# Paged latent-attention cache: seven half-unit page buffers, and a new order of the turning and the value matmuls

## The chip, the cores and the metric

One NeuronCore of one Trainium2 chip runs the whole program. The metric is the device time of one execution in microseconds (us), the median of several runs. TensorE multiplies matrices, VectorE and ScalarE work elementwise, GpSimd issues the indirect gathers here and nothing else, and SyncE issues all other DMAs.

## The reference

The program is one inference step of a decoder trunk with two layers, for 1024 prompt tokens and 8 decode tokens. Only the decode side of the first layer's latent attention is touched. For each of 8 sequences, 64 cache pages of 128 rows are picked through a page table; a row has 256 latent values and 32 rotated key values. Eight query heads attend to all 8192 rows, and the output is a weighted sum of the latent parts:

```python
past = cache_mla[i][page_table].reshape(b_sz, -1, MLA_KV_DIM)      # 8 x 8192 x 288
c_kv, k_pe = kv[..., :256], kv[..., 256:]
s = einsum('bqhc,btc->bhqt', q_lat, c_kv) + einsum('bqhr,btr->bhqt', q_pe, k_pe)
p = softmax(s * (64 + 32) ** -0.5)
lat = einsum('bhqt,btc->bqhc', p, c_kv)
```

## The kernel before

All on-chip data lie in one array of 128 partitions, `arena`; tiles are offsets in it. The program is a row of phases. Each engine ends a phase with `leave` and starts one with `enter`, which waits for TensorE, ScalarE and VectorE. The phases that matter here, with the number that `enter` waits for: the gated output of the other mixer (5), the queries (6, where TensorE goes in on its own wait), the cache rows (7), the prompt's attention (8), the paged decode attention (9), the output projection (11).

**The stage.** The paged attention (`pe_pages`, `act_pages`, `dve_pages`, `pool_pages`) runs 16 units, two for each sequence. A unit is 32 rows of 288 values on each of 128 partitions, 4.72 MB, and arrives by two indirect gathers of 16 rows each (`pool_gather`, L1047). Three buffers `KV[u % 3]` hold whole units; unit u may be fetched once `page_used` says that unit u-3's value matmuls are done.

**Work of a unit.**
- VectorE transposes it 32x32 blockwise in five steps (`turned`, L1167; `KJ` = 2, 2, 2, 2, 1 blocks of 32 columns) into two alternating buffers `KVT`; step n waits (`kt_used`) until the score step before the last has read its buffer.
- TensorE runs five score steps (`score`, L1072), which accumulate over all 288 columns in PSUM banks 0 to 3. The partitions used alternate between units, so that two units' scores can stand beside each other.
- VectorE finds the largest score (`peak`, L1172) once all five steps are done, and writes the negated bias (L1176). ScalarE takes the exponential (L1140). In VectorE's order the search of unit u-1 stands behind the first transpose of unit u and ahead of the second.
- TensorE turns the weights (`turn`, L1081, waits for the exponential), ScalarE copies them out of PSUM (L1146), TensorE multiplies them with the pages (`values`, L1092), and ScalarE copies the result (L1148).

**TensorE's order** is written out by hand. Within unit u it is: score steps one to three, turning of unit u-1, score steps four and five, values of unit u-1 (in the program's count the steps are 0 to 4). Instructions of one engine run in order.

**Around it.** `A_PB` begins the projected tiles; its first 4 x 1032 columns hold the gated output of the other mixer, which the output projection reads as half of its input (`mix_a`). Until now the page buffers started behind them, at `A_TOP`, with the first one at `A_X`, where x lay. SyncE's queue before and behind the stage: states of the gated mixer, page table, the cache rows of the prompt (L828), then behind the last unit the first output weights (L174) and x again (L1766).

Of the kernel before, what the change touches and what calls it, by code (L numbers as in the profile page):

```python
# [23 lines left out]
P = 128  # L24
D, SEQ, DEC = 1024, 1024, 8
T = SEQ + DEC
# [3 lines left out]
QL, KVL, ROPE, NOPE, VH, NH = 384, 256, 32, 64, 64, 8  # L30
KVD = KVL + ROPE
# [6 lines left out]
GP = PAGES // NG  # L38
# [14 lines left out]
A_X = 0  # L53
A_RING = A_X + KD * T
A_CONST = A_RING + 2 * SLOT
# [3 lines left out]
A_PB = A_SW + SW_SIZE  # L59
A_GV = A_PB + N_A * T  # L60
A_TMP = A_GV + (NT + 1) * 512
A_END = 53200
A_TOP = A_PB + 4 * T
A_L = A_CONST + CONST_SIZE

def build(nc, io):
    ctx = ExitStack()
    with ctx:
        arena = ctx.enter_context(nc.sbuf_tensor("arena", [P, A_END], F32))
# [6 lines left out]
        def sem(name):  # L76
            return ctx.enter_context(nc.semaphore(name))

        def at(off, *dims):
            n = int(np.prod(dims))  # L80
            v = arena[:, off:off + n]
            if len(dims) == 2:
                v = v.rearrange("p (a b) -> p a b", a=dims[0])
            elif len(dims) == 3:
                v = v.rearrange("p (a b c) -> p a b c", a=dims[0], b=dims[1])
            return v
# [60 lines left out]
        def enter(eng, k):  # L147

            for e in phase:
                eng.wait_ge(phase[e], k)  # L150
# [460 lines left out]
        def sp_gla_decode_out(sp, k):  # L611
            enter(sp, k)
            for pr in range(2):
                for hh in range(2):
                    sp.dma_start(io["gla_s"][0, :, 2 * pr + hh].rearrange("b k v -> k b v"),
                                 SG[64 * hh:64 * hh + 64, :, pr, :]).then_inc(out_done, 16)
# [394 lines left out]
        SLOTS = 2 * GP  # L1011
        U_SIZE = SLOTS * KVD
        UNITS = 2 * DEC
        KV = [at(q, SLOTS, KVD) for q in (A_X, A_TOP, A_TOP + U_SIZE)]
        KJ = (2, 2, 2, 2, 1)
        KN = len(KJ)
        KVT = [at(U_SIZE + q * SLOTS * 64, SLOTS * 64) for q in range(2)]
        QD4 = at(U_SIZE + 2 * SLOTS * 64, 9, DEC, NH)
        assert U_SIZE + 2 * SLOTS * 64 + 9 * DEC * NH <= A_CONST
# [5 lines left out]
        CW, CM_, CN, CL, CX = (at(o + q * 32, 32) for q in range(5)); o += 160  # L1025
        CWT = at(o, 2, DEC); o += 2 * DEC
        assert o <= A_SW + 3072, o
        OB = [at(A_CONST + 2 * P + SEQ + P, DEC, KVL), at(A_TOP + 2 * U_SIZE, DEC, KVL)]
        assert A_TOP + 2 * U_SIZE + DEC * KVL <= A_END - 4 * T
        CROW = at(A_TOP, 2, P)  # L1030
        SELW, WNX = at(A_TOP + 2 * P, 2, DEC, NH), at(A_TOP + 3 * P, DEC, NH)
        page_in = [sem(f"page_in{q}") for q in range(3)]
        page_used, ptab_in, pidx_ok = sem("page_used"), sem("ptab_in"), sem("pidx_ok")
        kt_in, kt_used, d_mx, d_neg, d_p, pt_ps, pt_cp, d_oc = (
            sem(x) for x in ("kt_in", "kt_used", "d_mx", "d_neg", "d_p", "pt_ps", "pt_cp", "d_oc"))
# [3 lines left out]
            sp.dma_start(ptab, io["ptab"]).then_inc(ptab_in, 16)  # L1039
            sp.dma_start(piece, io["piece"]).then_inc(ptab_in, 16)  # L1040

        def pool_gather(pool, u):

            if u >= 3:
                pool.wait_ge(page_used, u - 2)
            for g in range(2):
                pool.indirect_dma_start(  # L1047
                    KV[u % 3][:, g * GP:(g + 1) * GP, :].rearrange("p t c -> p (t c)"), None, cache_rows,
                    bass.IndirectOffsetOnAxis(ap=pidx[:, u // 2, 2 * (u % 2) + g:2 * (u % 2) + g + 1], axis=0)).then_inc(
                        page_in[u % 3], 16)  # L1050

        cache_rows = io["cache"][0].rearrange("n (q t) c -> (n q) (t c)", t=GP)

# [3 lines left out]
        def pe_pages(pe):  # L1057

            def score(u, ch):
                n = KN * u + ch  # L1060
                pe.wait_ge(kt_in, n + 1)
                if ch == 0 and u >= 2:
                    pe.wait_ge(d_p, u - 1)
                j0 = sum(KJ[:ch])
                kt = KVT[n % 2][:, 0:SLOTS * 32 * KJ[ch]].rearrange("p (t c) -> p t c", t=SLOTS)
                for jj in range(KJ[ch]):
                    j = j0 + jj
                    for g in range(2):
                        r = 64 * (u % 2) + 32 * g
                        for a in range(4):  # L1070
                            q = slice(32 * a, 32 * a + 32)
                            mm = pe.matmul(ps[r:r + NH, a, :], QD4[q, j, u // 2, :],  # L1072
                                           kt[q, g * GP:(g + 1) * GP, jj * 32:jj * 32 + 32], start=(j == 0), stop=(j == 8))
                mm.then_inc(kt_used, 1)

            def turn(u):
                pe.wait_ge(d_p, u + 1)
                if u:
                    pe.wait_ge(pt_cp, u)
                for t in range(GP):  # L1080
                    mm = pe.transpose(ps[:, 4 + t // 8, (t % 8) * 64:(t % 8) * 64 + 64], DP[half(u), t, :],  # L1081
                                      ident[half(u), half(u)])
                mm.then_inc(pt_ps, 1)

            def values(u):
                pe.wait_ge(pt_cp, u + 1)
                if u >= 2:
                    pe.wait_ge(d_oc, u - 1)
                for i in range(GP // 2):
                    for k in range(4):  # L1090
                        t = (k % 2) * (GP // 2) + i
                        mm = pe.matmul(ps[32 * k:32 * k + NH, 6 + u % 2, 0:KVL], PTD_[u % 2][:, t, k // 2, :],  # L1092
                                       KV[u % 3][:, (k // 2) * GP + t, 0:KVL], start=(i == 0), stop=(i == GP // 2 - 1))
                mm.then_inc(page_used, 1)

            for u in range(UNITS):
                score(u, 0)
                score(u, 1)
                score(u, 2)
                if u:  # L1100
                    turn(u - 1)
                score(u, 3)
                score(u, 4)
                if u:
                    values(u - 1)
            turn(UNITS - 1)
            values(UNITS - 1)

            for j in range(9):
                mm = pe.matmul(ps[0:DEC, 0, 0:DEC * NH], newT[0:32, j, :], QD4[0:32, j, :, :], start=(j == 0), stop=(j == 8))  # L1110
            pe.wait_ge(d_oc, UNITS)
            pe.transpose(ps[0:DEC, 1, 0:P], MST, ident[:, :])
            pe.transpose(ps[0:DEC, 1, P:2 * P], LST, ident[:, :]).then_inc(x_ps, 1)
            pe.wait_ge(x_cp, 1)
            for e in range(2):
                mm = pe.transpose(ps[:, 2, e * DEC:(e + 1) * DEC], CROW[0:DEC, e, :], ident[0:DEC, 0:DEC])
            mm.then_inc(x_ps, 1)
            pe.wait_ge(x_cp, 2)
            for hf in range(2):
                pe.matmul(ps[:, 3 + hf, 0:DEC * NH], newrow[0:DEC, hf * P:hf * P + P],  # L1120
                          WNX[0:DEC].rearrange("p b h -> p (b h)"), start=True, stop=False, skip_group_check=True)
                for b in range(DEC):
                    for e in range(2):
                        mm = pe.matmul(ps[:, 3 + hf, b * NH:(b + 1) * NH], OB[e][:, b, hf * P:hf * P + P], SELW[:, e, b, :],
                                       start=False, stop=(b == DEC - 1 and e == 1), skip_group_check=True)
            mm.then_inc(x_ps, 1)
            pe.wait_ge(x_cp, 3)
            for h in range(NH):
                for k in range(2):
                    mm = pe.matmul(ps[64 * (h % 2):64 * (h % 2) + 64, h % 2, (h // 2) * DEC:(h // 2 + 1) * DEC],  # L1130
                                   w_uv[:, k, h * 64:h * 64 + 64], latT[:, k, :, h], start=(k == 0), stop=(k == 1))
            leave("pe", pe, mm)
# [24 lines left out]
        def dve_pages(dve):  # L1157

            def turned(u, ch):
                n = KN * u + ch  # L1160
                if ch == 0:
                    dve.wait_ge(page_in[u % 3], 32 * (u // 3 + 1))
                if n >= 2:
                    dve.wait_ge(kt_used, n - 1)
                j0, w = sum(KJ[:ch]), 32 * KJ[ch]
                kt = KVT[n % 2][:, 0:SLOTS * w].rearrange("p (t c) -> p t c", t=SLOTS)
                dve.transpose(kt, KV[u % 3][:, :, j0 * 32:j0 * 32 + w]).then_inc(kt_in, 1)  # L1167

            def peak(u):
                r, b = half(u), u // 2  # L1170
# [54 lines left out]

        def pool_pages(pool):
            pool.wait_ge(pidx_ok, NG)
            for u in range(UNITS):
                pool_gather(pool, u)
                if u == 0:  # L1230
                    enter(pool, 9)

        def dve_mo_decode(dve):
            for q in range(2):
# [509 lines left out]
        def _(sp):  # L1744
# [14 lines left out]
            sp_gla_states(sp, 4)  # L1759
            sp_pages(sp)  # L1760
            sp_gla_decode_out(sp, 5)
            enter(sp, 7)
            sp_cache_rows(sp)
            sp_first_tiles(sp, io["w_out_a"], 0, KD, lambda u: [(page_used, UNITS)])
            for c in range(NCH):
                sp.dma_start(X[:, :, chunk(c)], io["x"][:, :, chunk(c)]).then_inc(x_in[c], 16)  # L1766
# [34 lines left out]
        def _(pe):  # L1801
# [9 lines left out]
            enter(pe, 10)  # L1811
            leave("pe", pe)
            enter(pe, 11)
            pe_tiles(pe, LB_OUTA, TB_OUTA, 8, KD, mix_a)
            leave("pe", pe)
            enter(pe, 12)
# [263 lines left out]
```

## Time and profile before

| | |
|---|---|
| runs of the kernel | 4210.34, 4210.48, 4214.45 us; median 4210.48 |
| the profiled execution | 4209.84 us |
| its span, first to last instruction | 4207.9 us |
| busy share of the span | PE 91%, VectorE 23%, ScalarE 14%, GpSimd 1% |
| mean granted TensorE clock | 0.928 of full speed |
| moved by DMA | 238.69 MB, 57 GB/s over the span |
| score matmuls of the stage (L1072) | 2304, busy 155.4 us, idle before them 56.7 us, by VectorE's transpose |
| transposes of the stage (L1167) | 80, busy 162.7 us, idle before them 74.9 us, 59.8 of it by the gathers |

A row of the trace is named by the kernel's line (L1072), the engine (PE is TensorE, DVE VectorE, ACT ScalarE, POOL GpSimd, SPq SyncE's queue), the operation and `out<-in`. In brackets behind a row of the timeline stands the idle time of its engine just before it, and what ended it. Neighbouring instructions of a line are merged into a row with their count. Matmuls overlap a little at their ends, so a block's busy time reaches some 0.07 us into the next.

### The profile page before, as it was taken

Reading aid. Unit: us, or ns where it says so; the run is one execution under the profiler, and the core shown is the slowest. Engines: PE = TensorE matmul, PEld = TensorE weight load, DVE = VectorE, ACT = ScalarE, POOL = GpSimd, SP = SyncE. Lnnn points to the kernel's source line nnn. Section 1 sums busy time; section 2 is a strip of 40 time slices with the busy share of each in tenths; the row PEclk is TensorE's granted clock in tenths of the full one; section 3 lists DMA queues with packets and bytes.
Section 4 is the critical chain, followed back from the end, with each engine's and each line's share of the span. In section 5 each row is a group of like instructions: output and inputs, shape, how many; then the busy total and the mean of one; then the engine's idle time right before and its main releaser. Section 6 shows DMA issues by size and latency. Waiting matters only on the chain. (4 is left out here: it accounts for less than half of the span.)

```text
span 4207.9 us, 41598 instructions
## 1 busy us (share of the span) xinstructions
PE 3815.0 (91%) x17695; PEld 2496.0 (59%) x17695; DVE 951.8 (23%) x1531; ACT 573.8 (14%) x1217; POOL 30.4 (1%) x36
## 2 busy tenths in 40 slices
PE   9985689788989999999979899899778999999996
PEld 5664356322656666666646768767525666666663
DVE  0043545676120000000020420502542000000003
ACT  0123223111030000000030110300203000000003
POOL 0000000010000000000000000000000000000000
PEclk9987799999899999999989999799569999999997
DMA  3101100465211111010101001212301101111100
GB/s 121 47 18 22 57 1 1 181 276 220 71 33 38 40 40 40 30 51 28 41 10 60 24 33 40 89 38 90 127 25 38 40 30 40 40 40 41 41 27 40
DMA packets 54110, 238.69 MB, mean 57 GB/s; under 512 B 5120, under 2 KB 16776, under 8 KB 40432
## 3 DMA queue, kind: packets, MB, share of 16 engines
q1 hardware_dynamic: 49392, 161.61, 10.9%
q0 software_dynamic: 4608, 75.50, 4.4%
q8 instruction: 83, 1.36, 0.1%
q14 instruction: 27, 0.22, 0.0%
HBM read 216.99 MB, written 20.10 MB: 56 GB/s over the span
## 5 line engine op out<-in xcount | busy, mean ns | idle before, releaser
L206 PE MATMUL ps<-arena 128*128 128x344 f32 x4512 | 1324.8, 457 | 28.4 <-ACT arena L331 12.3
L379 PE MATMUL ps<-arena 128*128 128x344 f32 x4224 | 1228.3, 454 | 8.6 <-ACT arena L331 8.6
L206 PEld LDWEIGHTS ps<-arena 128*128 128x128 f32 x4512 | 866.0, 192 | 485.6 <-issue 45.9
L379 PEld LDWEIGHTS ps<-arena 128*128 128x128 f32 x4224 | 805.4, 191 | 432.5 <-issue 16.4
L397 DVE TENSOR_TENSOR arena<-arena,ps 128x344 f32 x132 | 67.6, 513 | 1129.2 <-ACT arena L389 1129.2
L250 PE MATMUL ps<-arena 128*128 128x256 f32 (+1 forms) x1152 | 264.9, 392 | 2.1 <-DVE arena L260 2.1
L250 PEld LDWEIGHTS ps<-arena 128*128 128x128 f32 (+1 forms) x1152 | 231.3, 244 | 35.7 <-issue 5.9
L232 DVE SCALAR_TENSOR_TENSOR arena<-arena,ps 128x344 f32 x96 | 49.3, 513 | 738.9 <-PE ps L206 738.9
L389 ACT ACTIVATE arena<-ps 128x344 f32<-128x344 f32 x132 | 60.2, 457 | 1096.6 <-PE ps L379 1096.6
L1072 PE MATMUL ps<-arena 32*8 32x512 f32 x2304 | 155.4, 661 | 56.7 <-DVE arena L1167 56.7
L1167 DVE STREAM_TRANSPOSE arena<-arena 128x2048 f32<-128x2048 f32 (+1 forms) x80 | 162.7, 2074 | 74.9 <-DMA arena<-in_cache,arena 59.8
L337 ACT ACTIVATE arena<-arena 128x2752 f32<-128x2752 f32 x12 | 30.0, 2498 | 871.7 <-DVE arena L317 871.3
L222 DVE COPY arena<-ps 128x344 f32 x57 | 29.5, 517 | 525.9 <-PE ps L206 525.9
L1072 PEld LDWEIGHTS ps<-arena 32*8 32x8 f32 x2304 | 32.7, 89 | 159.3 <-DVE arena L1167 93.3
L1416 ACT ACTIVATE arena<-arena 128x128 f32<-128x128 f32 (+1 forms) x192 | 84.0, 441 | 277.4 <-DVE arena L1442 277.3
L1375 PE MATMUL ps<-arena 128*128 128x128 f32 x280 | 54.6, 345 | 48.4 <-ACT arena L1416 47.9
L1388 PE MATMUL ps<-arena 128*128 128x64 f32 x560 | 91.8, 331 | 0.0
L1388 PEld LDWEIGHTS ps<-arena 128*128 128x128 f32 x560 | 91.6, 253 | 0.0
L879 PE MATMUL ps<-arena 96*128 96x512 f32 (+3 forms) x192 | 77.6, 514 | 1.3 <-DVE arena L966 1.3
L260 DVE COPY arena<-ps 128x256 f32<-128x256 f32 (+1 forms) x72 | 30.4, 423 | 208.7 <-PE ps L250 208.6
L1375 PEld LDWEIGHTS ps<-arena 128*128 128x128 f32 x280 | 39.0, 174 | 60.4 <-ACT arena L1416 59.5
L1364 PE MATMUL ps<-arena 64*128 64x128 f32 x560 | 70.3, 388 | 4.0 <-DVEq L155 4.0
(247 smaller groups left out, 2162.5 us busy)
## 6 DMA issues: line engine op xcount, KB each, us to landing
arena<-in_w_fi SPq DMA_DIRECT2D x44, 1024.0 KB, 4.7
arena<-in_w_fo SPq DMA_DIRECT2D x16, 1408.0 KB, 6.0
arena<-in_w_qk SPq DMA_DIRECT2D x24, 512.0 KB, 3.4
arena<-in_c SPq DMA_DIRECT2D x5, 2048.0 KB, 12.2
arena<-in_x SPq DMA_DIRECT2D x6, 1376.0 KB, 11.9
arena<-in_w_a SPq DMA_DIRECT2D x14, 512.0 KB, 3.5
out_dp<-arena SPq DMA_DIRECT2D x26, 256.0 KB, 2.4
scratch_o<-arena SPq DMA_DIRECT2D x24, 264.0 KB, 2.1
```

What stands on the lines that cost most here:

```text
L206: mm = pe.matmul(ps[:, 3 * u + c, 0:C], w[:, k, :], rhs(k)[:, chunk(c)], start=(k == 0), stop=(k == kt - 1))
L250: mm = pe.matmul(ps[0:m, 6 + n % 2, 0:256], X[:, k, sl], w[:, k, :], start=(k == 0), stop=(k == KD - 1))
L379: mm = pe.matmul(ps[:, 2 * c + g, 0:C], w[:, g, k, :], X[:, k, chunk(c)], start=(k == 0), stop=(k == KD - 1))
L389: act.activation(GATE[c], ps[:, 2 * c, 0:C], ACT.Silu).then_inc(ffn_gate, 1)
L397: dve.tensor_tensor(flat[:, bass.ds(2 * T * i + u * T + c * C, C)], GATE[c], ps[:, 2 * c + 1, 0:C], ALU.mult).then_inc(ffn_free, 1)
L879: mm = pe.matmul(ps[:, 2 * (u % 2) + c // 512, 0:w], QH[0:96, h, i * P:(i + 1) * P], KH[h % 2][0:96, c:c + w], start=True, stop=True)
L1072: mm = pe.matmul(ps[r:r + NH, a, :], QD4[q, j, u // 2, :], kt[q, g * GP:(g + 1) * GP, jj * 32:jj * 32 + 32], start=(j == 0), stop=(j == 8))
L1167: dve.transpose(kt, KV[u % 3][:, :, j0 * 32:j0 * 32 + w]).then_inc(kt_in, 1)
L1364: mm = pe.matmul(ps[:, bank, off + side * P:off + side * P + P], q, QK[r, 4 + h // 2, block_slice(g, kb)], start=True, stop=True)
L1375: mm = pe.transpose(ps[:, 4 + j // 2, (j % 2) * 2 * P + side * P:(j % 2) * 2 * P + side * P + P], DS[u % 2][:, j, side * P:side * P + P], ...
L1388: mm = pe.matmul(ps[:, 6 + u % 2, j * 64:j * 64 + 64], DPT[u % 2][:, j, side * P:side * P + P], VB[:, kb, h * 64:h * 64 + 64], start=(side ...
L1416: act.activation(DS[u % 2][:, j, 0:nk], DS[u % 2][:, j, 0:nk], ACT.Exp, bias=DMX[:, u % 2, j:j + 1], scale=DIL_SCALE, accum_out=OG[blk % 2 ...
```

## The change

**Buffers.** The three buffers give way to a ring of seven places for half units (`RING_AT`): two at `A_X`, five at `A_PB`, which now takes in the gated output's tiles. Half n = 2u or 2u+1 of unit u lies at place n mod 7. Where a unit's halves are neighbours in memory it is transposed as before; otherwise (units 3, 4, 10, 11) each step is two transposes of half width. Half n may be fetched once unit (n-7)//2 is used. The semaphores of arrival are four, by unit.

**Gated output.** It is stored to a scratch tensor in HBM behind `enter(sp, 6)`, and loaded back once unit 13 is used. GpSimd waits for the store before half 2, TensorE for the load before the output projection.

**Order.** The turning of unit u-1 moves from behind the third score step of unit u to behind the first; its value matmuls from behind the fifth to between the fourth and the fifth.

```diff
--- before.py
+++ after.py
@@ -1011,9 +1011,23 @@
         SLOTS = 2 * GP
         U_SIZE = SLOTS * KVD
         UNITS = 2 * DEC
-        KV = [at(q, SLOTS, KVD) for q in (A_X, A_TOP, A_TOP + U_SIZE)]
+        H_SIZE = GP * KVD
+        RING_AT = (A_X, A_X + H_SIZE) + tuple(A_PB + q * H_SIZE for q in (4, 3, 2, 1, 0))
+        NR = len(RING_AT)
+
+        def parts(u):
+            return sorted((RING_AT[n % NR], n) for n in (2 * u, 2 * u + 1))
+
+        def joined(u):
+            (lo, _), (hi, _) = parts(u)
+            return hi == lo + H_SIZE
+
+        def kv_half(u, g):
+            return at(parts(u)[g][0], GP, KVD)
+
         KJ = (2, 2, 2, 2, 1)
         KN = len(KJ)
+        assert RING_AT[(2 * UNITS - 5) % NR] == A_PB and A_PB + H_SIZE >= A_TOP
         KVT = [at(U_SIZE + q * SLOTS * 64, SLOTS * 64) for q in range(2)]
         QD4 = at(U_SIZE + 2 * SLOTS * 64, 9, DEC, NH)
         assert U_SIZE + 2 * SLOTS * 64 + 9 * DEC * NH <= A_CONST
@@ -1025,11 +1039,14 @@
         CW, CM_, CN, CL, CX = (at(o + q * 32, 32) for q in range(5)); o += 160
         CWT = at(o, 2, DEC); o += 2 * DEC
         assert o <= A_SW + 3072, o
-        OB = [at(A_CONST + 2 * P + SEQ + P, DEC, KVL), at(A_TOP + 2 * U_SIZE, DEC, KVL)]
-        assert A_TOP + 2 * U_SIZE + DEC * KVL <= A_END - 4 * T
+        OB = [at(A_CONST + 2 * P + SEQ + P, DEC, KVL), at(A_PB + 5 * H_SIZE, DEC, KVL)]
+        assert A_PB + 5 * H_SIZE + DEC * KVL <= A_END - 4 * T
         CROW = at(A_TOP, 2, P)
         SELW, WNX = at(A_TOP + 2 * P, 2, DEC, NH), at(A_TOP + 3 * P, DEC, NH)
-        page_in = [sem(f"page_in{q}") for q in range(3)]
+        page_in = [sem(f"page_in{q}") for q in range(4)]
+        gla_kept, gla_back = sem("gla_kept"), sem("gla_back")
+        gla_store = scratch["o"][0].rearrange("(p a) w -> p (a w)", p=P)[:, 0:4 * T]
+        GLA_OUT = arena[:, A_PB:A_PB + 4 * T]
         page_used, ptab_in, pidx_ok = sem("page_used"), sem("ptab_in"), sem("pidx_ok")
         kt_in, kt_used, d_mx, d_neg, d_p, pt_ps, pt_cp, d_oc = (
             sem(x) for x in ("kt_in", "kt_used", "d_mx", "d_neg", "d_p", "pt_ps", "pt_cp", "d_oc"))
@@ -1039,15 +1056,16 @@
             sp.dma_start(ptab, io["ptab"]).then_inc(ptab_in, 16)
             sp.dma_start(piece, io["piece"]).then_inc(ptab_in, 16)
 
-        def pool_gather(pool, u):
-
-            if u >= 3:
-                pool.wait_ge(page_used, u - 2)
-            for g in range(2):
-                pool.indirect_dma_start(
-                    KV[u % 3][:, g * GP:(g + 1) * GP, :].rearrange("p t c -> p (t c)"), None, cache_rows,
-                    bass.IndirectOffsetOnAxis(ap=pidx[:, u // 2, 2 * (u % 2) + g:2 * (u % 2) + g + 1], axis=0)).then_inc(
-                        page_in[u % 3], 16)
+        def pool_gather(pool, n):
+
+            u = n // 2
+            g = [q for _, q in parts(u)].index(n)
+            if n >= NR:
+                pool.wait_ge(page_used, (n - NR) // 2 + 1)
+            pool.indirect_dma_start(
+                kv_half(u, g).rearrange("p t c -> p (t c)"), None, cache_rows,
+                bass.IndirectOffsetOnAxis(ap=pidx[:, u // 2, 2 * (u % 2) + g:2 * (u % 2) + g + 1], axis=0)).then_inc(
+                    page_in[u % 4], 16)
 
         cache_rows = io["cache"][0].rearrange("n (q t) c -> (n q) (t c)", t=GP)
 
@@ -1090,19 +1108,19 @@
                     for k in range(4):
                         t = (k % 2) * (GP // 2) + i
                         mm = pe.matmul(ps[32 * k:32 * k + NH, 6 + u % 2, 0:KVL], PTD_[u % 2][:, t, k // 2, :],
-                                       KV[u % 3][:, (k // 2) * GP + t, 0:KVL], start=(i == 0), stop=(i == GP // 2 - 1))
+                                       kv_half(u, k // 2)[:, t, 0:KVL], start=(i == 0), stop=(i == GP // 2 - 1))
                 mm.then_inc(page_used, 1)
 
             for u in range(UNITS):
                 score(u, 0)
+                if u:
+                    turn(u - 1)
                 score(u, 1)
                 score(u, 2)
-                if u:
-                    turn(u - 1)
                 score(u, 3)
-                score(u, 4)
                 if u:
                     values(u - 1)
+                score(u, 4)
             turn(UNITS - 1)
             values(UNITS - 1)
 
@@ -1159,12 +1177,17 @@
             def turned(u, ch):
                 n = KN * u + ch
                 if ch == 0:
-                    dve.wait_ge(page_in[u % 3], 32 * (u // 3 + 1))
+                    dve.wait_ge(page_in[u % 4], 32 * (u // 4 + 1))
                 if n >= 2:
                     dve.wait_ge(kt_used, n - 1)
                 j0, w = sum(KJ[:ch]), 32 * KJ[ch]
                 kt = KVT[n % 2][:, 0:SLOTS * w].rearrange("p (t c) -> p t c", t=SLOTS)
-                dve.transpose(kt, KV[u % 3][:, :, j0 * 32:j0 * 32 + w]).then_inc(kt_in, 1)
+                if joined(u):
+                    dve.transpose(kt, at(parts(u)[0][0], SLOTS, KVD)[:, :, j0 * 32:j0 * 32 + w]).then_inc(kt_in, 1)
+                else:
+                    for g in range(2):
+                        ins = dve.transpose(kt[:, g * GP:(g + 1) * GP, :], kv_half(u, g)[:, :, j0 * 32:j0 * 32 + w])
+                    ins.then_inc(kt_in, 1)
 
             def peak(u):
                 r, b = half(u), u // 2
@@ -1225,10 +1248,11 @@
 
         def pool_pages(pool):
             pool.wait_ge(pidx_ok, NG)
-            for u in range(UNITS):
-                pool_gather(pool, u)
-                if u == 0:
+            for n in range(2 * UNITS):
+                if n == 2:
                     enter(pool, 9)
+                    pool.wait_ge(gla_kept, 16)
+                pool_gather(pool, n)
 
         def dve_mo_decode(dve):
             for q in range(2):
@@ -1759,8 +1783,13 @@
             sp_gla_states(sp, 4)
             sp_pages(sp)
             sp_gla_decode_out(sp, 5)
+            enter(sp, 6)
+            sp.dma_start(gla_store, GLA_OUT).then_inc(gla_kept, 16)
             enter(sp, 7)
             sp_cache_rows(sp)
+            sp.wait_ge(gla_kept, 16)
+            sp.wait_ge(page_used, (2 * UNITS - 5) // 2 + 1)
+            sp.dma_start(GLA_OUT, gla_store).then_inc(gla_back, 16)
             sp_first_tiles(sp, io["w_out_a"], 0, KD, lambda u: [(page_used, UNITS)])
             for c in range(NCH):
                 sp.dma_start(X[:, :, chunk(c)], io["x"][:, :, chunk(c)]).then_inc(x_in[c], 16)
@@ -1811,6 +1840,7 @@
             enter(pe, 10)
             leave("pe", pe)
             enter(pe, 11)
+            pe.wait_ge(gla_back, 16)
             pe_tiles(pe, LB_OUTA, TB_OUTA, 8, KD, mix_a)
             leave("pe", pe)
             enter(pe, 12)
```

## Rows read from the trace of the kernel before

**Rows 1.** Waits from 764 to 1060 us: engine, line waited for, total us, times, longest.
```profile
DVE arena L1167 <- DMA arena<-in_cache,arena: 59.8, 10, 7.6
```

**Rows 2.** Timeline of TensorE: start us, us, engine, line, operation, [idle before, its releaser].
```profile
799.00 2.78 PE L1072 MATMUL ps<-arena 32*8 32x512 f32 x48
...
805.29 1.93 PE L1072 MATMUL ps<-arena 32*8 32x512 f32 x32
...
810.52 1.93 PE L1072 MATMUL ps<-arena 32*8 32x512 f32 x32 [0.26 <-DVE arena L1167]
812.38 1.22 PE L1081 MATMUL ps<-arena 64*128 64x64 f32 x16
813.53 2.78 PE L1072 MATMUL ps<-arena 32*8 32x512 f32 x48
816.24 3.64 PE L1092 MATMUL ps<-arena 128*8 128x256 f32 x64
823.49 3.28 PE L1072 MATMUL ps<-arena 32*8 32x512 f32 x32 [3.61 <-DVE arena L1167]
...
980.69 1.93 PE L1072 MATMUL ps<-arena 32*8 32x512 f32 x32 [1.52 <-DVE arena L1167]
...
1031.59 3.17 PE L1072 MATMUL ps<-arena 32*8 32x512 f32 x32 [3.42 <-DVE arena L1167]
1036.30 4.93 PE L1072 MATMUL ps<-arena 32*8 32x512 f32 x64 [1.54 <-DVE arena L1167]
...
1045.02 3.64 PE L1092 MATMUL ps<-arena 128*8 128x256 f32 x64
1051.23 1.21 PE L1081 MATMUL ps<-arena 64*128 64x64 f32 x16 [2.57 <-ACT arena L1140]
1052.90 5.16 PE L1092 MATMUL ps<-arena 128*8 128x256 f32 x64 [0.46 <-ACT arena L1146]
```

**Rows 3.** Timeline of VectorE, same columns.
```profile
801.11 2.31 DVE L1167 STREAM_TRANSPOSE arena<-arena 128x2048 f32<-128x2048 f32 x1 [1.80 <-PE ps L1072]
803.45 2.29 DVE L1172 TENSOR_REDUCE arena<-ps 64x1 f32<-64x2048 f32 x1
...
805.96 7.84 DVE L1167 STREAM_TRANSPOSE arena<-arena 128x2048 f32<-128x2048 f32 x4
821.12 2.31 DVE L1167 STREAM_TRANSPOSE arena<-arena 128x2048 f32<-128x2048 f32 x1 [7.33 <-DMA arena<-in_cache,arena]
...
1045.19 2.29 DVE L1172 TENSOR_REDUCE arena<-ps 64x1 f32<-64x2048 f32 x1 [2.11 <-PE ps L1072]
```

**Rows 4.** Timeline of GpSimd, same columns: the first gather of a pair.
```profile
805.66 0.94 POOL L1047 DMA_INDIRECT arena<-in_cache,arena  x1 [31.50 <-PE ps L1092]
```

**Rows 5.** Stretches: length, busy us (instructions) of PE, PEld, DVE, ACT, POOL, clock, DMA, GB/s.
```profile
430.00:494.00 64.00, 54.99 (x180) 31.29 (x180) 45.91 (x86) 19.13 (x31) 0.00 (x0) 0.94 0.00 0
857.00:867.00 10.00, 7.45 (x97) 1.45 (x98) 9.93 (x6) 2.06 (x2) 0.00 (x0) 0.83 0.98 415
1051.30:1052.50 1.20, 1.13 (x16) 1.00 (x16) 0.00 (x0) 0.03 (x1) 0.00 (x0) 1.00 0.00 0
1052.70:1056.00 3.30, 3.10 (x32) 1.19 (x36) 0.00 (x0) 0.14 (x1) 0.00 (x0) 0.50 0.02 5
```

**Rows 6.** DMA issues: count, KB each, median us from issue to landing.
```profile
arena<-in_c SPq DMA_DIRECT2D x5, 2048.0 KB, 12.2
```

**Rows 7.** Groups by shape, 764 to 1060 us: count, busy us, mean ns.
```profile
L1167 DVE STREAM_TRANSPOSE arena<-arena 128x1024 f32<-128x1024 f32 x16 | 19.3, 1206 | 0.0
```

**Rows 8.** Timeline of ScalarE, columns as in rows 2.
```profile
805.96 1.96 ACT L1140 ACTIVATE arena<-ps,arena 64x2048 f32<-64x2048 f32 x1 [0.17 <-DVE arena L1176]
...
1049.12 1.96 ACT L1140 ACTIVATE arena<-ps,arena 64x2048 f32<-64x2048 f32 x1
```

**Rows 9.** First line of the page.
```profile
span 4207.9 us, 41598 instructions
```

## The prediction

> **What bounds the kernel now.** I read the page first: TensorE is busy nearly everywhere, so no single engine is the answer, and the change touches one stage only, the decode attention over the paged cache. There I asked who waits for whom, then followed VectorE, TensorE, ScalarE and GpSimd through one unit each. The stage runs 16 units. Its only large wait outside the compute engines is VectorE's for the gathered pages: 59.8 us in 10 waits [rows 1]. Unit 2 shows the pace without it: first score step at 805.29, its last value matmul over at 816.24 + 3.64 = 819.88, so 14.6 us [rows 2]. Unit 3 then starts only at 823.49, because its transpose waited 7.33 us for DMA [rows 2, 3]. This happens in every second unit: from unit 2 (805.29) to unit 15 (1031.59) there are 13 periods in 226.30 us, 17.41 us each [rows 2]. So the stage alternates between a compute-bound unit and a DMA-bound one. A pair of gathers issued at 805.66 was usable at 821.12, 15.5 us later [rows 3, 4], although the queues move 415 GB/s while they run [rows 5], which is 11.4 us for the 4.72 MB of a unit: latency and late release cost the rest.
>
> **The ring.** Seven half-unit buffers replace three whole ones. The second half of unit u may now be fetched once unit u-3's pages are used, its first half once unit u-4's are. I call a unit's time from its first score step. With the unit derived below (16.70 us), unit u-3's values end 0.85 us before unit u-1 begins, and unit u's first transpose is due 12.5 us into unit u-1: 13.4 us of lead. The half issued first needs the 15.5 us of a pair less 5.7 us for the other half's 2.36 MB at 415 GB/s, 9.8 us. It fits with 3.6 us to spare, and the other half has a unit more. I expect VectorE's waits for DMA to vanish except at unit 1, whose pages are asked for at the stage's start as now. A fifth gather in that first burst comes last in its queue and takes nothing from the earlier ones.
>
> **Saving and restoring the gate tiles.** 2064 KB go out and come back. The store is issued while the query stage runs, when the DMA engines moved 0 GB/s for 64 us [rows 5]. The load is issued on SyncE's queue after unit 13 is used, with some 29 us of this stage still to come (0.85 + 16.70 + 11.6, from the sums below); a load of 2048 KB lands in 12.2 us [rows 6]. Behind it on SyncE stand the output weights and the reload of x, which wait for unit 15 anyway. Both cost nothing; uncovered, each would cost up to 12.2 us. The waits that GpSimd gets in front of its third gather, and TensorE in front of the output projection, are met long before.
>
> **Split transposes.** A unit whose halves do not lie side by side (3, 4, 10, 11) takes ten transposes for five. A half-width one takes 1.21 us [rows 7], two 2.41 against 2.31 for the whole [rows 3]: 0.1 us each, one of them on the path of each unit, so some 0.5 us in all (bounds 0 and 2).
>
> **The new order on TensorE.** This is the term that decides. VectorE's search for the largest score of unit u needs all five score steps. Now the value matmuls stand in front of the fifth, and turning, which needs the exponential of those scores, stands right behind the next unit's first step. So between the fifth step and the turning lies a serial chain, and TensorE has one step of 1.86 us to cover it. Step by step, from the end of the fifth step: search starts 0.17 later (unit 15's fifth step is over when the next block starts, at 1045.02, and its search starts at 1045.19) [rows 2, 3]; exponential 2.51 after it (805.96 less 803.45) [rows 3, 8]; turning 2.11 after that (1051.23 less 1049.12) [rows 2, 8]. That is 4.79 us, of which 1.86 are covered: **2.93 us idle in every unit**. Then turning 1.15 (812.38 to 813.53), score step two 1.86 (810.52 to 812.38) [rows 2]. The fourth transpose shares a buffer with the second, so it waits for score step two: 0.25 (799.00 + 1.86 to 801.11) and 2.37 from its start to the score step that it feeds (821.12 to 823.49); step three hides beside it. Then step four 1.86, values 3.57 (3.64 less the overlap), step five 0.85 (2.71 less 1.86) [rows 2, 3]. Sum: 4.79 + 1.15 + 1.86 + 0.25 + 2.37 + 1.86 + 3.57 + 0.85 = **16.70 us** for a unit. In the order of before, the search ran beside the 3.57 us of values and the exponential beside step one, which is why its units need 14.6 us. The change removes 3.6 us of DMA wait in every second unit and adds 2.1 us to each.
>
> **Sum without the clock.** 13 x (16.70 - 17.41) = -9.2. Unit 1 starts with its pages as now, but gets the turning in front of its second step while the clock is low: +0.7, an estimate. Split transposes +0.5. The end: now 26.5 us from unit 15's start to the last value matmul (1031.59 to 1058.06); then 16.70 + 4.79 + 1.15 + 0.52 + 5.16 = 28.3, with turning, its copy (1052.38 to 1052.90) and values at their lengths of now [rows 2]: +1.9. Total -6.1 us.
>
> **The clock.** TensorE idles 2.93 us in each unit. The rows on either side: an idle 1.52 us left the clock at full speed (the step behind it took 1.93) [rows 2]. [...] In unit 15, behind idle 3.42 us, step one took 3.17 and steps two and three together 4.93 (3.79 at full clock): +2.4 in all [rows 2]. All seven units with a DMA wait show a slow first step; they are in the 17.41 already. [...] One row is not a law, and the periods' lengths shift the idle time against whatever the chip looks at, so I take a fall in 9 of 13 units, at 2.0 us (between 1.52 and 2.4): +18. Ends: none, and 13 x 2.4 = +31. Net: -6.1 + 18 = **+11.9 us**. The profiled execution took 4209.84 us (span 4207.9 [rows 9] and 1.9 around it), 0.6 below the median of the runs, 4210.48. Added to that median: 4222.4.
>
> [...]
>
> **Rivals.** (1) The clock holds in most units (0 to 4 falls): -6 to +2, 4204 to 4212. [...] 22%. (2) The chain is shorter than I read it, and a unit takes the 14.6 us of now: 13 x (14.6 - 17.41) = -36.5, so some 4175. Against it: each wait stands in the program and none has other work on TensorE in front. 8%. (3) The slow side of the same mechanism: the clock stays down through several stretches, as behind a stalled unit, in nearly every unit: beyond +25, 4236 and more. For it: idle time inside a slow stretch kept it slow in unit 15, where two steps still ran slow 5 us later. 5%. (4) The ring does not feed: the halves arrive late after all and every second unit waits its 3.6 us on top: +23 more, 4235 or above. Against it: 3.6 us of slack. 3%.
>
> **How the numbers follow.** The forecast (5 to 13 falls, so +1.4 at 1.5 us each to +25; 4212 to 4235) has 62%. A measurement of this kernel can tell about 0.2%, 8.4 us, from no change. Slower by over that: 44 of the forecast's 62, and rivals 3 and 4: 52%. Within it: the forecast's lower part, 18, and most of rival 1, 16: 34%. Faster: rival 2 and the rest of rival 1, 14%. The range must take in rival 1 to hold 8 in 10: 4202 to 4234.
>
> **What would show it.** Right: VectorE's waits for DMA fall from 59.8 us to under 12 (unit 1 alone); a new wait of TensorE's turning (L1081's successor) for ScalarE, some 15 times 2.9 us; VectorE's search waits for TensorE; periods of 16.7 us where the clock holds, 18 to 19 where it falls; the granted clock at 0.50 between 857 and 1020 more often than now. Wrong: periods of 14.6 us (then the search does not wait for step five), or DMA waits that stay. If the clock never falls, the chain was right and only that term was wrong. Nothing outside 764 to 1060 us should move by more than 1 us.

## The result and the profile after

The changed kernel takes 4240.67 us (median of 5 runs, 4229.81 to 4241.59); the kernel before, in the runs beside it, 4210.48 us (4206.31 to 4214.45). The ratio is 1.0064, 95% interval 1.0050 to 1.0079: **30 us slower**. The forecast was 4222.4, range 4202 to 4234. The direction was right; the size was missed, and the time lies outside the range.

The profiled execution took 4241.59 us. Its page, the span first, then the groups of the score steps (now L1090), of the whole-width transposes (now L1186; those of half width are L1189) and of the turning (now L1099):

```profile
span 4239.7 us, 41624 instructions
...
L1090 PE MATMUL ps<-arena 32*8 32x512 f32 x2304 | 151.7, 689 | 19.7 <-DVE arena L1186 17.1
...
L1186 DVE STREAM_TRANSPOSE arena<-arena 128x2048 f32<-128x2048 f32 (+1 forms) x60 | 122.9, 2079 | 48.1 <-PE ps L1090 42.8
...
L1099 PE MATMUL ps<-arena 64*128 64x64 f32 x256 | 29.2, 298 | 56.2 <-ACT arena L1158 56.2
```

The waits of the stage, 764 to 1100 us (who waited for whom, total us, times, longest):

```profile
PE ps L1099 <- ACT arena L1158: 56.2, 16, 4.7
...
DVE arena L1195 <- PE ps L1090: 35.9, 15, 5.5
...
DVE arena L1186 <- DMA arena<-in_cache,arena: 4.8, 1, 4.8
```

The wait for DMA that was 59.8 us in 10 waits [rows 1] is down to 4.8 in one, at unit 1. The ring does what it is for. In its place stand 56.2 us in which TensorE's turning waits for ScalarE's exponential, which was idle time only once before [rows 2], and 35.9 us in which VectorE's search (now L1195) waits for the fifth score step.

TensorE's timeline, two units and the end (start us, us, engine, line, operation, [idle before, its releaser]):

```profile
805.15 2.17 PE L1090 MATMUL ps<-arena 32*8 32x512 f32 x48
810.94 1.97 PE L1099 MATMUL ps<-arena 64*128 64x64 f32 x16 [3.62 <-ACT arena L1158]
812.84 5.72 PE L1090 MATMUL ps<-arena 32*8 32x512 f32 x64
818.93 1.93 PE L1090 MATMUL ps<-arena 32*8 32x512 f32 x32 [0.38 <-DVE arena L1186]
820.79 3.64 PE L1110 MATMUL ps<-arena 128*8 128x256 f32 x64
824.36 2.17 PE L1090 MATMUL ps<-arena 32*8 32x512 f32 x48
830.15 1.56 PE L1099 MATMUL ps<-arena 64*128 64x64 f32 x16 [3.61 <-ACT arena L1158]
831.63 4.86 PE L1090 MATMUL ps<-arena 32*8 32x512 f32 x64
...
1049.83 2.17 PE L1090 MATMUL ps<-arena 32*8 32x512 f32 x48
...
1068.14 1.07 PE L1090 MATMUL ps<-arena 32*8 32x512 f32 x16
1073.94 1.96 PE L1099 MATMUL ps<-arena 64*128 64x64 f32 x16 [4.73 <-ACT arena L1158]
1076.37 5.37 PE L1110 MATMUL ps<-arena 128*8 128x256 f32 x64 [0.46 <-ACT arena L1164]
```

VectorE's, same columns, in the first of these units: the search, the last two transposes, and the first one of the next unit:

```profile
806.32 2.29 DVE L1195 TENSOR_REDUCE arena<-ps 64x1 f32<-64x2048 f32 x1 [2.19 <-PE ps L1090]
...
816.57 3.44 DVE L1186 STREAM_TRANSPOSE arena<-arena 128x2048 f32<-128x2048 f32 x2 [3.23 <-PE ps L1090]
821.04 2.37 DVE L1189 STREAM_TRANSPOSE arena<-arena 128x1024 f32<-128x1024 f32 x2 [1.03 <-PE ps L1090]
```

I now count a unit's period from one fifth score step to the next (the fifth step is the first 16 of the 48 matmuls in a row `x48`, the next unit's first step the other 32). At 805.15 the fifth step of unit 1 and the first of unit 2 begin. The search starts at 806.32, the turning at 810.94, with 3.62 us of idle ahead. The same block of the next unit begins at 824.36, so 19.21 us after; the next period takes 18.40, and the two lengths alternate. From 805.15 to 1049.83 there are 13 periods of 18.82 us on average, where before they were 17.41 [rows 2].

The clock in three stretches of unit 2 (length, then busy us of PE, PEld, DVE, ACT, POOL, granted clock, DMA share, GB/s):

```profile
805.20:807.30 2.10, 2.10 (x51) 0.55 (x48) 0.98 (x1) 0.37 (x1) 1.48 (x2) 1.00 0.40 88
807.40:810.90 3.50, 0.00 (x0) 0.00 (x0) 3.44 (x3) 2.05 (x2) 0.30 (x1) 0.91 0.79 327
811.00:814.50 3.50, 3.50 (x32) 2.04 (x40) 2.33 (x2) 0.37 (x1) 0.00 (x0) 0.50 0.99 427
```

Through the idle 3.5 us it is still up most of the time, 0.91; then, with TensorE busy in all of the 3.5 us that follow, it is 0.50. The turning takes 1.97 us for 1.22, and steps two and three 5.72; at full clock two steps in a row take 3.64, as the filler's rows show below. In every second unit, as at 830.15, the fall comes a little later (1.56 and 4.86 us; from 826.60 to 830.10 us the clock is 1.00, from 830.20 to 833.70 it is 0.58). Step four is back at full clock in every unit (1.93).

**Where the 31.8 us of span went** (4207.9 before, 4239.7 now). The stage's last value matmul ends at 1081.74 (1076.37 + 5.37) and ended at 1058.06: 23.7 us. Of these, the 13 periods between the end of unit 2's first step (807.22, now 807.32) and of unit 15's (1034.76, now 1052.00) make 17.1, the end behind it (23.3, now 29.7) 6.4, and unit 2's first step ends 0.1 later (rounded figures). The other 8.1 us are in stages that the change does not touch. Nearly all of it lies in the dilated attention of the second layer, from its first to its last matmul, in the same columns, for the kernel before:

```profile
2372.70:3011.40 638.70, 579.08 (x2808) 470.67 (x2808) 181.19 (x318) 112.46 (x455) 0.00 (x0) 0.87 0.15 54
```

and for the changed one:

```profile
2396.50:3042.00 645.50, 586.14 (x2807) 477.60 (x2808) 181.43 (x318) 112.41 (x455) 0.00 (x0) 0.86 0.15 54
```

638.7 us became 645.5, which is 6.8 of the 8.1, with the clock at 0.86 for 0.87. I come back to it.

### The profile page after: what moved, and what is told of

It is laid out like the page before. It is cut to its first block and busy times, and to the rows that moved or that the text cites. A ratio compares the mean times of both kernels' runs of the same rounds, so it can differ in the third digit from the quotient of the medians.

```text
span 4239.7 us, 41624 instructions
## 1 busy us (share of the span) xinstructions
PE 3831.4 (90%) x17695; PEld 2512.5 (59%) x17695; DVE 954.0 (23%) x1551; ACT 573.7 (14%) x1217; POOL 30.4 (1%) x36
## 5 line engine op out<-in xcount | busy, mean ns | idle before, releaser
L1090 PE MATMUL ps<-arena 32*8 32x512 f32 x2304 | 151.7, 689 | 19.7 <-DVE arena L1186 17.1
L1186 DVE STREAM_TRANSPOSE arena<-arena 128x2048 f32<-128x2048 f32 (+1 forms) x60 | 122.9, 2079 | 48.1 <-PE ps L1090 42.8
L1090 PEld LDWEIGHTS ps<-arena 32*8 32x8 f32 x2304 | 33.0, 92 | 117.3 <-issue 81.8
L1099 PE MATMUL ps<-arena 64*128 64x64 f32 x256 | 29.2, 298 | 56.2 <-ACT arena L1158 56.2
```

Source lines behind the costliest of these rows:

```text
L1090: mm = pe.matmul(ps[r:r + NH, a, :], QD4[q, j, u // 2, :], kt[q, g * GP:(g + 1) * GP, jj * 32:jj * 32 + 32], start=(j == 0), stop=(j == 8))
L1186: dve.transpose(kt, at(parts(u)[0][0], SLOTS, KVD)[:, :, j0 * 32:j0 * 32 + w]).then_inc(kt_in, 1)
```

## Experiments

**One part each.** The change has two parts that can be separated, the ring (with its store, load and split transposes) and the order on TensorE, and the order has two moves. Four kernels take them apart.

The ring with the order of before:

```diff
                 score(u, 0)
-                if u:
-                    turn(u - 1)
                 score(u, 1)
                 score(u, 2)
+                if u:
+                    turn(u - 1)
                 score(u, 3)
+                score(u, 4)
                 if u:
                     values(u - 1)
-                score(u, 4)
```

> The changed buffers (ring of seven, store and load of the gated output, split transposes) with TensorE's order of before: turning behind the third score step, values behind the fifth. My theory (the order costs, the ring pays): the DMA waits are gone and the value matmuls cover the search again, so a unit takes 14.6 us, as the undisturbed units of before: 13 x (14.6 - 17.4) = -36.5, some 4174 us, with VectorE's DMA wait only at unit 1 (under 6 us). Rival (the ring itself costs, by later gathers, by the extra 4.2 MB or by the split transposes): 4210 or more. A middle value, 4190 to 4200, would say that the half-unit lead does not suffice for every unit in this order, since the pages are released 0.85 us later.

Measured: **4175.87 us** (4 runs, 4173.88 to 4179.91), with 4213.45 for the kernel before beside it; ratio 0.9915, interval 0.9899 to 0.9932. Its TensorE timeline for one unit:

```profile
864.07 1.93 PE L1090 MATMUL ps<-arena 32*8 32x512 f32 x32
867.11 1.93 PE L1090 MATMUL ps<-arena 32*8 32x512 f32 x32 [1.11 <-DVE arena L1186]
869.30 1.93 PE L1090 MATMUL ps<-arena 32*8 32x512 f32 x32 [0.26 <-DVE arena L1186]
871.16 1.21 PE L1099 MATMUL ps<-arena 64*128 64x64 f32 x16
872.30 2.78 PE L1090 MATMUL ps<-arena 32*8 32x512 f32 x48
875.01 3.64 PE L1110 MATMUL ps<-arena 128*8 128x256 f32 x64
878.58 1.93 PE L1090 MATMUL ps<-arena 32*8 32x512 f32 x32
```

and its wait for DMA, 764 to 1060 us:

```profile
DVE arena L1186 <- DMA arena<-in_cache,arena: 9.7, 3, 5.9
```

and a search of its VectorE timeline:

```profile
876.75 2.28 DVE L1195 TENSOR_REDUCE arena<-ps 64x1 f32<-64x2048 f32 x1
```

864.07 to 878.58 is 14.5 us, with 1.11 and 0.26 of idle in it and every step at full clock (1.00 from 808 to 1008 us). Values now run from 875.01 to 878.58, and the search runs beside them. The units are 4.3 us shorter than in the changed kernel (14.5 for 18.8), and values stand at the end of each, so pages have less time; they are waited for a little, 9.7 us in 3 waits. So the ring is worth 38 us in the order of before, and the changed kernel has lost all of that and 30 us more to its order.

The new order with the three whole buffers, which is the reverse:

```diff
                 score(u, 0)
+                if u:
+                    turn(u - 1)
                 score(u, 1)
                 score(u, 2)
-                if u:
-                    turn(u - 1)
                 score(u, 3)
-                score(u, 4)
                 if u:
                     values(u - 1)
+                score(u, 4)
```

> The three whole buffers of before with the new order alone. My theory: the serial chain of search, exponential and turning (5.8 us from the start of the fifth score step) sets a unit of 16.7 us at full clock and 18.8 with the fall of the clock in each, and the pages come in time by themselves at that pace, so this is as slow as the changed kernel: 4230 to 4242, and VectorE's DMA waits are small although no buffer was added. Rival (the order is harmless and the buffers cost): near 4210.

Measured: 4238.36 us (4 runs, 4235.35 to 4241.72), ratio 1.0061, interval 1.0044 to 1.0078. The two waits that matter, to 1060 us (the lines are those of before):

```profile
PE ps L1081 <- ACT arena L1140: 50.7, 15, 3.6
...
DVE arena L1167 <- DMA arena<-in_cache,arena: 14.1, 8, 3.2
```

As slow as the whole change, within what can be told. With this order the old buffers are nearly enough: the pages are late by only 14.1 us in 8 waits, and the 13 periods are 18.81 us on average, where with the ring they were 18.82: the waits for pages do not lengthen a unit. The ring brings nothing that can be told once the order is changed.

The ring with the early turning alone:

```diff
                 score(u, 3)
+                score(u, 4)
                 if u:
                     values(u - 1)
-                score(u, 4)
```

> The ring, with the turning moved early as in the change, but the values left behind the fifth score step. The search then runs beside the values again, and only about 1 us of idle stands in front of the turning. If the values' place is what costs: a unit of 14.7 us, 4172 to 4180 us, clock full in most units. If the early turning is what costs: 4220 or more.

Measured: 4177.65 us, one run. First step, turning, steps two and three:

```profile
878.51 1.92 PE L1090 MATMUL ps<-arena 32*8 32x512 f32 x32
881.28 1.21 PE L1099 MATMUL ps<-arena 64*128 64x64 f32 x16 [0.84 <-ACT arena L1158]
882.42 3.64 PE L1090 MATMUL ps<-arena 32*8 32x512 f32 x64
```

The turning waits 0.84 us (0.94 at most), the clock stays up (1.00 from 808 to 1010 us), and every unit from unit 2 on has an undisturbed turning (1.21 or 1.22 us). The early turning by itself is harmless.

The ring with the early values alone:

```diff
                 score(u, 0)
-                if u:
-                    turn(u - 1)
                 score(u, 1)
                 score(u, 2)
+                if u:
+                    turn(u - 1)
                 score(u, 3)
```

> The ring, with the values in front of the fifth score step as in the change, but the turning left behind the third. If the values' place is what costs: the search waits for the fifth step, VectorE's second transpose stands behind the search, and the second score step waits for that, so TensorE idles about 3 us behind the first step although the turning is late; the clock falls again, a unit of 17.5 to 18.8 us, 4222 to 4240 us. If it was the turning's place: 14.6 us a unit and some 4175.

Measured: 4232.15 us, one run. Fifth and first step, then steps two and three, then the turning:

```profile
876.52 2.17 PE L1090 MATMUL ps<-arena 32*8 32x512 f32 x48
882.57 6.55 PE L1090 MATMUL ps<-arena 32*8 32x512 f32 x64 [3.88 <-DVE arena L1186]
889.05 1.21 PE L1099 MATMUL ps<-arena 64*128 64x64 f32 x16
```

Here TensorE idles 3.88 us in front of step two, for VectorE's second transpose, which stands behind the search; the two steps take 6.55 us, at a clock of 0.54. The wait moves to another instruction and stays as long. **It is the place of the values that costs**: whatever TensorE does behind the next unit's first step needs the search of the fifth step's scores, directly or through VectorE's queue, and the 3.57 us of value matmuls that covered it are gone.

The length of the stage in the traces, from its first score matmul to the end of its last value matmul, says the same without the rest of the program: 286.6 us before, 310.2 in the changed kernel, 306.7 with the order alone, 247.9 with the ring alone, 249.0 with the early turning added to it, 299.8 with the early values added to it. So on top of the ring the values alone cost 51.9 us, the turning alone 1.1, and both together 62.3. Why the turning costs some 9 us more when the values are early too was not taken apart.

**The clock.** The changed kernel with eight matmuls that nobody needs in the idle time:

```diff
+            FILL = 8
             for u in range(UNITS):
                 score(u, 0)
                 if u:
+                    for _ in range(FILL):
+                        pe.matmul(ps[:, 7 - u % 2, KVL:2 * KVL], ones[:, :], causal[:, 0:KVL], start=True, stop=True)
                     turn(u - 1)
```

> The changed kernel, with eight matmuls whose results nobody reads (128 x 256, some 0.43 us each, 3.4 us in all) between each unit's first score step and the turning, inside the 3.62 us that TensorE idles there. They lie beside the serial chain and don't lengthen it. If the fall of the clock is what each unit loses above its chain: the granted clock stays at 1.00, the turning takes 1.2 us again and score steps two and three 3.8, and a unit takes 5.79 + 1.14 + 1.86 + 0.25 + 2.37 + 1.86 + 3.57 = 16.8 us for the 18.8 of the changed kernel: 13 x 2.0 = 26 us less, some 4214 us, near the time of before. Rival (the steps are slow behind the idle time for a reason other than the clock): 4235 or more.

Measured: **4208.32 us** (10 runs, 4204.23 to 4212.29), ratio to the kernel before 0.9989, interval 0.9979 to 0.9998. One unit (L1119 is the filler; its eight matmuls are 16 instructions in the trace, 0.46 us for each matmul):

```profile
811.28 2.17 PE L1090 MATMUL ps<-arena 32*8 32x512 f32 x48
813.38 3.72 PE L1119 MATMUL ps<-arena 128*128 128x256 f32 x16
817.07 1.22 PE L1099 MATMUL ps<-arena 64*128 64x64 f32 x16
818.22 3.64 PE L1090 MATMUL ps<-arena 32*8 32x512 f32 x64
822.62 1.93 PE L1090 MATMUL ps<-arena 32*8 32x512 f32 x32 [0.76 <-DVE arena L1189]
824.48 3.64 PE L1110 MATMUL ps<-arena 128*8 128x256 f32 x64
828.05 2.17 PE L1090 MATMUL ps<-arena 32*8 32x512 f32 x48
```

and a stretch with the clock, columns as above:

```profile
824.40:842.80 18.40, 17.58 (x276) 8.44 (x272) 14.15 (x14) 2.80 (x4) 1.87 (x2) 1.00 0.66 268
```

The turning still starts 5.79 us behind the fifth step (811.28 to 817.07), as in the changed kernel, so the filler has not moved it; but it now takes 1.22 us and steps two and three 3.64, and the granted clock is 1.00 (in the changed kernel 0.91 in the same stretch). 811.28 to 828.05 is 16.77 us, and the 13 periods are 16.78 on average, where the prediction's chain without the clock said 16.70. TensorE is busy 3.7 us more in each unit, and the kernel is 32 us faster than the changed one. The stage takes 282.0 us for 310.2, some 28 less; the rest lies in stages that the filler does not touch. The difference between 18.82 and 16.78, 2.04 us a unit, was the clock.

The same with three matmuls:

```diff
-            FILL = 8
+            FILL = 3
```

> As the filler of eight, but with three such matmuls (1.3 us), so that 2.3 us of idle stay in front of the turning. In the kernel before, 2.57 us idle was followed by a fall once and 1.5 us never. If 2.3 us is enough in most units: as the changed kernel, 4230 to 4240. If it is not: 4214 as with eight. I expect falls in about half of the units, 4220 to 4230.

Measured: 4226.25 us, one run. Turning and steps two and three of two neighbouring units:

```profile
829.00 1.21 PE L1099 MATMUL ps<-arena 64*128 64x64 f32 x16 [2.11 <-ACT arena L1161]
830.14 5.34 PE L1090 MATMUL ps<-arena 32*8 32x512 f32 x64
...
847.46 1.22 PE L1099 MATMUL ps<-arena 64*128 64x64 f32 x16 [2.13 <-ACT arena L1161]
848.61 3.64 PE L1090 MATMUL ps<-arena 32*8 32x512 f32 x64
```

Both have 2.1 us of idle in front of the turning. In the first, the clock falls behind the turning, from 1.00 to 0.51 in the next 3.5 us, and the two steps take 5.34; in the second it stays up at 1.00, 3.64. Of the 14 units from unit 2 on, 9 show a turning or steps slowed like this and 5 do not. The 13 periods are 18.01 us on average, 1.23 above the filler's, with 8 of the 9 falls in them: 2.0 us for each again. The time, too, lies between those of the other two kernels.

**The store and the load.** The ring with the order of before, without them (the output projection then reads cache pages in place of the gated output):

```diff
-            enter(sp, 6)
-            sp.dma_start(gla_store, GLA_OUT).then_inc(gla_kept, 16)
...
-            sp.wait_ge(gla_kept, 16)
-            sp.wait_ge(page_used, (2 * UNITS - 5) // 2 + 1)
-            sp.dma_start(GLA_OUT, gla_store).then_inc(gla_back, 16)
...
-                    pool.wait_ge(gla_kept, 16)
...
-            pe.wait_ge(gla_back, 16)
```

> The ring with TensorE's order of before, without storing the gated output and loading it back, and without the waits for the two transfers (left out: the gated mixer's part of the output projection then reads cache pages in its place). It prices the store and load. My theory: nothing, 4172 to 4180 us, like the ring with the order of before. Rival (the load takes bandwidth from the last gathers, or holds up SyncE's queue in front of the output weights): 3 to 12 us faster.

Measured: 4173.44 us (4 runs, 4172.39 to 4180.95), ratio 0.9911, interval 0.9894 to 0.9927. With them it was 0.9915, so no difference that can be told. In the changed kernel the two transfers landed in (count, KB, us to landing):

```profile
scratch_o<-arena SPq DMA_DIRECT2D x1, 2064.0 KB, 6.3
arena<-scratch_o SPq DMA_DIRECT2D x1, 2064.0 KB, 8.7
```

**The untouched stages.** The dilated attention is the same code in all nine kernels. From its first to its last matmul it took 638.7, 645.5, 641.9, 641.5, 645.2, 648.5, 638.4, 646.4 and 643.7 us in the traces of before, after and the seven in the order above. The longest, that of the early values alone:

```profile
2383.20:3031.70 648.50, 594.18 (x2808) 485.30 (x2808) 181.63 (x318) 112.21 (x455) 0.00 (x0) 0.85 0.15 54
```

The clock there was 0.85 at the longest and 0.87 at the shortest, and the length goes neither with the ring nor with the order: the new order has 638.4 (with filler) and 645.5, the ring with the old order 641.9 and 643.7. A second such place lies ahead of the paged stage, in the prompt's attention: the stage's first score matmul starts at 770.8 to 772.7 us in seven of the traces, but at 777.6 in that of the order alone and 778.5 in that of the filler, where the granted clock from 600 to 700 us was 0.94 and 0.93 and not 0.98 or 0.99. So 6.8 us of the changed kernel's loss in the profiled run lie in a stage whose length differs like this between traces of the same code. Each kernel was traced once, and what decides the length was not tried. Of the changed kernel's five runs, 12 us apart, the fastest has a mean granted clock of 0.925 and the two slowest 0.921; that this is the clock of these stages is only argued.

## Why the prediction was half right

**The ring** was right: waits for DMA under 12 us (4.8), store and load free, split transposes small (a pair 2.37 us for 2.31). The lead was enough. The fifth gather of the first burst took nothing from the earlier ones: unit 1's transpose waited 4.83 us for its pages before and after.

**The chain** was right as a mechanism and nearly in size: a unit at full clock takes 16.78 us (filler), against 16.70. Its own sum had three lengths off. The search starts 1.17 us behind the start of the fifth step (805.15 to 806.32), not 1.02, which makes 5.79 to the turning and not 5.64: 0.15 more. From the end of the turning to step four it is 4.40 us (818.22 to 822.62), not 4.48: 0.08 less. And the fifth step and the next unit's first one together take 2.17 us and not 2.71, so that TensorE idles 3.62 us and not 2.93. This last one does not lengthen the unit, since the chain and not TensorE sets it, but it decides the next point.

**The clock** was the step that failed: the term of +18 us, for a fall in 9 of 13 units at 2.0 us. The price was right (2.04), the number was not: it fell in 13 of 13, and in unit 15 as well, for which the sum had nothing. The 9 of 13 rested on an idle time of 2.93 us and two rows below it, 1.52 (no fall) and 2.57 (one fall). No run shows that count, nor that it matters where in a period the idle time lies: both were my estimate, with a price between the slow values behind the 2.57 us (5.16 us for 3.64, so 1.5) and unit 15's 2.4 [rows 2]; what the runs showed in their place is 13 falls of 13, at 2.04 us. The true idle time was 3.62, which lies among the DMA stalls of before, 3.42 and 3.61 us, and these had all been followed by a slow step [rows 2]. In the prediction's own count, 13 periods from start to start, the stage was to grow by 9.3 us (-9.2, +0.5 and +18) and grew by 18.4 (17.41 to 18.82): 9.1 more. Of these, 8.5 are the falls (13 x 2.04 = 26.5 for 18), the rest the chain. (The 17.1 above is the same growth with the slow first step of unit 15 before, 1.2 us, counted in.) And 9 in 13 was no good guess even at its own idle time: the short filler, with 2.1 us of idle, less than the 2.93 that I had counted with, already had 9 falls in 14, and the one idle time of 2.57 us that each kernel with the values in their old place has at its end was followed by slow matmuls in all of them. No run shows what 2.93 us in every unit would have done.

Rival 1 had the clock hold in most units, with 0 to 4 falls. That did not come: it fell in 13 of 13, and already 2.1 us of idle, with TensorE at work before and after, was followed by a fall in 9 units of 14 (short filler). In the other 5 it was not, and idle times of 2.11 and 2.13 us stand on both sides, so in that run the length of the idle time alone does not decide.

**The end** was forecast at +1.9 and measured at +6.4, or +5.2 in the prediction's count, which starts at the beginning of unit 15's first step (that step was slow before, 1.2 us longer). Of the 3.3 us missing, 1.5 is unit 15's fall (its period, 1049.83 to 1068.14, is 18.31 us for 16.78), and 1.0 the turning, its copy and the values at the very end, which run slow too (1.96 and 5.37 us; before, 1.21 and 5.16). The rest is the chain and the overlap of the two steps.

**Outside the stage** I wrote that nothing should move by more than 1 us. The dilated attention moved by 6.8. This was the second step that failed: a stage that nobody touched can differ by several us between two traces, as the nine show. Without it, the profiled run would have lain at 4234.8 us, just above the range. Of the 19.9 us by which the span's growth (31.8) passed the forecast's +11.9, 9.1 are thus in the 13 periods, 3.3 at the end and 8.1 outside; unit 1, put at +0.7, came to +0.1 and gives 0.6 back.

**Rival 3** named the time that came, 4236 and more, for a clock that stays down longer at each fall than the forecast took. That is not what the stage shows: a fall cost 2.4 and 1.6 us in turn, 2.04 on average (periods of 19.2 and 18.4 for 16.78), step four ran at full clock in every unit, and the stage's 23.7 us lie below that rival's +25. What carried the time past 4236 was the 8.1 us outside.

**Rival 2** (units of 14.6 us, some 4175) is what the ring gives without the new order: 14.5 us and 4175.87. The argument against it, that with the new order the waits are real, held.

## What to carry to other kernels

When an instruction is moved on an engine that works in order, ask what it was covering: the value matmuls stood behind the fifth score step and hid VectorE's search of those scores, and releasing pages earlier was worth nothing beside that. Judge each part of a change alone; here one part was worth 38 us and the other cost more than it. Look at what stands behind an idle time of TensorE, too: here each one of 3.6 us cost 2 us more in slow work behind it, and matmuls without use in it bought that back (18.82 us a unit to 16.78).

## What the hardware did that I had not expected

- The fifth score step of a unit and the first of the next, 48 matmuls in a row, take 2.17 us; 48 matmuls within one unit take 2.78 [rows 2]. The two units write different partitions of PSUM; that they run side by side for that reason was not tried.
- 2.1 us of idle between busy stretches was followed by a fall of the clock in 9 units of 14, and a filler of 3.7 us of matmuls without use made the stage 28 us shorter and the kernel 32 us faster.
- The clock in the dilated attention, code that no kernel here changed, was 0.85 to 0.87 over nine traces, and its length 638.4 to 648.5 us.
